# Two transformer layers written out in the program of every engine instead of a loop with a counter in a register

## The chip, the cores and the metric

The kernel runs on one core of one Trainium2 chip. Times are device microseconds (us) of one execution. A core has five engines with a program each: TensorE (PE; its weight loads are listed apart as PEld), VectorE (DVE), ScalarE (ACT), GpSimd (POOL) and SyncE (SP), which here only starts transfers. The engines run side by side and meet at semaphores. Each reads its own stream of instructions, and the blocks of these streams are brought by DMA, on queues of their own.

## What is computed

The reference has two blocks, one behind the other, on 256 tokens of width 1024. The first block (one layer: gated mixing, a small attention, neighbourhood attention, then a mixture of 64 experts) isn't touched by the change. The second block has two layers of the same form:

```python
def second_block(x, w_in, w_branch_sb, w_branch_moba, w_out, ln_mix_g, ln_mix_b,
              w_ffn_gate, w_ffn_up, w_ffn_down, ln_ffn_g, ln_ffn_b):
    for l in range(DEPTH_2):
        mix = hybrid_mixer(x, w_in[l], w_branch_sb[l], w_branch_moba[l], w_out[l])
        x = layer_norm_2(DEEPNORM_ALPHA * x + mix, ln_mix_g[l], ln_mix_b[l])
        ffn = swiglu_2(x, w_ffn_gate[l], w_ffn_up[l], w_ffn_down[l])
        x = layer_norm_2(DEEPNORM_ALPHA * x + ffn, ln_ffn_g[l], ln_ffn_b[l])
    return x
```

`DEPTH_2` is 2. `hybrid_mixer` projects x to queries, keys, values and gates, runs two attentions of 8 heads each, and merges them; `swiglu_2` has a hidden width of 2816. All is in float32.

## The kernel before

The program of each engine is one function in `build` (SP at line 638, POOL at 774, PE at 835, ACT at 1457, DVE at 1747), written by hand in the order in which the engine shall work. Nothing is scheduled by a compiler: an engine takes its instructions in order, and waits on semaphores where a line says so.

The second block is written once on each engine, as the body of a loop that the engine itself runs: `sp.Fori(0, L2)` at line 762, `pool.Fori` at 828, `pe.Fori` at 1290, `act.Fori` at 1597, `dve.Fori` at 2202. The counter `layer` is in a register. So what a wait waits for depends on a register: `wait_full`, `wait_bank`, `wait_out` (lines 558 to 568), `wait_weights` (585) and `wait_split` (592) compute `n + layer * per` on the engine ahead of most waits, and DVE does it for its waits on itself too (`settle`, line 1760). At the end of the body the engine adds one to the counter, compares, and jumps back to the head of the body. The loops of the engines aren't tied together by a barrier. One engine meets another only at the semaphores of the work.

The work in a layer, as far as it is spoken of below:

- Weights come from memory into a ring of 9 slots of 1 MB (`weight_ring`), started by SP at line 683 as slots come free. SP is ahead of the others: it starts the first nine loads of a layer while the last products of the layer before still run.
- PE multiplies in a form in which each operand is held as a high and a low part. ACT makes the high part of a weight unit (`high`, line 1606, 128x2048), DVE the low part (`low`, line 2232), which counts `split_ready`; PE waits for that in `wait_split`.
- A layer ends with `layer_norm` on DVE (lines 2209 to 2225), tile 0 and then tile 1 of x. For its root it needs ACT (line 1744, 128x1). DVE's line 2225 writes the new x.
- A layer begins with PE turning x: `turn_tile(("l_xT",), x, t, layer)`, line 840, four groups of four 128x128. The fourth group needs the bank of the first one back. ACT writes the high part of each group (line 1611), DVE the low part (2239), which gives the bank back. Ahead of that ACT makes the high parts of the units `("qs", 0)` and `("qs", 1)`, and DVE the low part of the first. With all four groups turned PE begins the projections at line 1286.
- The two heavy stages behind that: projections and attentions (lines 1273, 1286, 1315, 1341), and the feed-forward part (lines 1446 and 1426).

The lines of a loop body's head, on ACT:

```python
            with act.Fori(0, L2) as layer:
                ...
                high("l_in", "qs", 0)
                high("l_in", "qs", 1)
                turned_high("l_xT")
```

## Time and profile before

| | us |
|---|---|
| runs of the kernel before, median of 3 | 1749.34 (1748.9 to 1750.45) |
| the profiled execution, its own time | 1753.3 |
| its span (first to last record) | 1751.3 |
| begin of the first layer's projections on PE (line 1286) | 936.72 |
| begin of the second layer's projections on PE (line 1286) | 1350.23 |
| end of the last product of the first layer on PE | about 1330.2 |

The profiled execution took 3.96 us longer than the median of the unprofiled runs, and its span is 2.0 us shorter than its own time. Sums are made against the profiled execution and then carried over to the median by that distance. Times inside the trace are us from the start of the span. "Issue" in the chain of work is time in which the engine waited for no semaphore that the profile shows. A "q" behind an engine's name (ACTq) means its sequencer, which takes the register, branch and semaphore instructions; these aren't counted as busy time.

### The profile page before, as it was taken

To read this page: it belongs to the slowest core of one execution; us is meant where nothing else is said; L and a number is where in the kernel's file an instruction comes from. 1 tells how busy PE (TensorE), PEld (TensorE's weight loads), DVE (VectorE), ACT (ScalarE), POOL (GpSimd) and SP (SyncE) were. 2 spreads that over 40 slices of the span, in tenths; PEclk is the share of its full clock that TensorE was granted. 3 is DMA by queue.
4 is the path that set the end of the run, shared out by engine and by line. 5 is a ranking of instruction groups with operands and counts; after the bars stand their busy time and mean duration, and the time that the engine had idled before them with its cause. 6 is when DMAs were issued, how large, how long until landed. Compare 5 with 4: busy or idle time off the path is not lost.

```text
span 1751.3 us, 22473 instructions
## 1 busy us (share of the span) xinstructions
PE 1644.5 (94%) x8908; PEld 1130.2 (65%) x8909; DVE 791.5 (45%) x1161; ACT 564.1 (32%) x800; POOL 40.8 (2%) x49
## 2 busy tenths in 40 slices
PE   4999999989999999999996999899996999989998
PEld 2745545456444444445446777799995887789997
DVE  3117933143222222222226765755445585765454
ACT  2013430021111111111113666444332465634341
POOL 0410010000000000000000000000000000000000
PEclk9999999999999999999997999999997999989999
DMA  9944874651999999999972435545444444545550
GB/s 357 275 139 150 307 260 155 233 200 69 421 421 421 421 421 421 422 421 421 421 303 107 160 129 193 173 139 198 164 168 146 145 145 145 193 144 181 180 168 25
DMA packets 148300, 418.66 MB, mean 239 GB/s; under 512 B 6960, under 2 KB 55104, under 8 KB 123168
## 3 DMA queue, kind: packets, MB, share of 16 engines
q1 hardware_dynamic: 134688, 335.15, 51.7%
q10 hardware_dynamic: 8784, 63.97, 8.8%
q0 software_dynamic: 4720, 18.03, 3.4%
q8 instruction: 76, 1.25, 0.3%
q14 instruction: 32, 0.26, 0.0%
HBM read 416.07 MB, written 2.95 MB: 239 GB/s over the span
## 4 chain that ended last, share of the span: by engine, by line
PE 88%; DVE 5%; issue 3%; ACT 2%; SPq 1%; DMA 1%; DVEq 0%; ACTq 0%
PE bank L1446 15%; PE bank L1172 13%; PE bank L1273 13%; PE bank L871 9%; PE bank L1183 7%; PE bank L1426 6%; PE bank L1154 4%; PE bank L1193 3%; PE bank L840 3%; PE bank L1286 3%; PE bank L1010 3%; PE bank L884 2%; SPq L683 1%; DVE ring_low L2232 1%; PE bank L1117 1%
## 5 line engine op out<-in xcount | busy, mean ns | idle before, releaser
L2232 DVE TENSOR_TENSOR ring_low<-weight_ring,high_ring 128x2048 fp32r<-128x2048 f32 x94 | 211.6, 2287 | 64.1 <-ACT high_ring L1606 63.4
L1172 PE MATMUL bank<-weight_ring,arena 128*64 128x512 f32 x800 | 232.5, 593 | 1.8 <-issue 1.1
L1273 PE MATMUL bank<-high_ring,split 128*128 128x512 f32 x640 | 209.8, 402 | 0.0
L1446 PE MATMUL bank<-split,high_ring 128*128 128x256 f32 x1088 | 199.4, 285 | 3.1 <-issue 3.1
L1446 PE MATMUL bank<-split,ring_low 128*128 128x256 f32 x704 | 200.9, 285 | 0.0
L1606 ACT ACTIVATE high_ring<-weight_ring 128x2048 fp32r<-128x2048 f32 x94 | 175.2, 1903 | 22.8 <-issue 10.2
L1446 PEld LDWEIGHTS bank<-split,high_ring 128*128 128x128 f32 x1088 | 172.4, 193 | 4.6 <-issue 3.9
L1172 PEld LDWEIGHTS bank<-weight_ring,arena 128*64 128x64 f32 x800 | 75.9, 137 | 148.5 <-issue 148.3
L871 PE MATMUL bank<-weight_ring,arena 128*128 128x512 f32 (+1 forms) x416 | 165.0, 557 | 4.0 <-ACT arena L1485 3.2
L1273 PE MATMUL bank<-ring_low,split 128*128 128x512 f32 x384 | 154.6, 403 | 0.0
L1273 PEld LDWEIGHTS bank<-high_ring,split 128*128 128x128 f32 x640 | 123.0, 192 | 32.8 <-issue 3.3
L1446 PEld LDWEIGHTS bank<-split,ring_low 128*128 128x128 f32 x704 | 135.4, 192 | 0.0
L871 PEld LDWEIGHTS bank<-weight_ring,arena 128*128 128x128 f32 x416 | 78.7, 194 | 86.8 <-issue 82.6
L1183 PE MATMUL bank<-weight_ring,arena 128*64 128x512 f32 x400 | 120.5, 598 | 0.7 <-DVE arena L2084 0.7
L1172 PE MATMUL bank<-arena 128*64 128x512 f32 x256 | 112.8, 593 | 0.0
L2141 DVE SCALAR_TENSOR_TENSOR arena<-bank,cols,arena 128x256 f32<-128x256 f32 x33 | 16.0, 484 | 195.2 <-ACT arena L1571 195.2
L2156 DVE TENSOR_TENSOR split<-bank,split 128x512 fp32r<-128x512 f32 x66 | 45.6, 691 | 125.9 <-ACT split L1578 125.9
L1578 ACT ACTIVATE split<-bank 128x512 fp32r<-128x512 f32 x66 | 39.4, 597 | 146.0 <-PE bank L1183 146.0
L840 PE MATMUL bank<-const,arena 128*128 128x128 f32 (+1 forms) x514 | 73.5, 282 | 12.3 <-DVE arena L2013 4.4
L1154 PEld LDWEIGHTS bank<-routed 128*128 128x128 f32 x544 | 66.7, 190 | 27.4 <-issue 27.4
L1273 PEld LDWEIGHTS bank<-ring_low,split 128*128 128x128 f32 x384 | 73.6, 192 | 15.0
L1571 ACT ACTIVATE arena<-bank 128x256 f32<-128x256 f32 x33 | 12.7, 384 | 211.1 <-PE bank L1172 211.1
(289 smaller groups left out, 2336.1 us busy)
## 6 DMA issues: line engine op xcount, KB each, us to landing
weight_ring<-in_w_in SPq DMA_DIRECT2D x62, 1024.0 KB, 7.7
weight_ring<-in_w_e_gate SPq DMA_DIRECT2D x49, 1024.0 KB, 9.0
weight_ring<-in_w_e_up SPq DMA_DIRECT2D x49, 1024.0 KB, 12.9
weight_ring<-in_w_e_down ACTq DMA_DIRECT2D x46, 1024.0 KB, 9.9
weight_ring<-in_w_ada SPq DMA_DIRECT2D x24, 1024.0 KB, 13.6
weight_ring<-in_w_ffn_gate SPq DMA_DIRECT2D x22, 1024.0 KB, 5.5
weight_ring<-in_w_ffn_up SPq DMA_DIRECT2D x22, 1024.0 KB, 7.9
weight_ring<-in_w_ffn_down SPq DMA_DIRECT2D x22, 1024.0 KB, 5.5
```

The costliest lines, as they stand in the source:

```text
L840: return nc.tensor.transpose(dst, src, k("ident")[0:m, 0:m])
L871: last = mm(bank(key)[:, 0:cols_], left[:, n, t * P:(t + 1) * P], wv[:, j, :], start=(n == 0), stop=(n == kts * len(units_) - 1))
L1010: last = mm(bank((name, n, t))[:, :], hT[:, 0, kt, t * P:(t + 1) * P], w(weights, 4, CHUNK)[:, kt % 4, :], start=(kt == 0), stop=(kt == KT ...
L1154: last = mm(down_banks[j][:, s_ * QUAD * CAP:s_ * QUAD * CAP + n], h2s[:, part, t, kt, :], onehot[:, q % 2, t, 0:n], start=(t == 0 and par ...
L1172: last = mm(hidden_bank[side * CAP:(side + 1) * CAP, :].rearrange("p (j n) -> p j n", n=FF), xgT[:, p // 2 % 2, kt, at:at + CAP], hidden_u ...
L1183: last = mm(down_banks[n][side * CAP:(side + 1) * CAP, :], hidT[:, p % 2, at:at + CAP], down_unit(e % DOWN_UNITS)[:, f, n * CHUNK:(n + 1) ...
L1193: last = mm(y_bank(n, t)[:, :], sent[:, p % 3, t * P:(t + 1) * P], ys[:, part, n * CHUNK:(n + 1) * CHUNK], start=False, stop=(p == PAIRS a ...
L1273: last = mm(bank(key)[:, :], left[:, a_, n, t * P:(t + 1) * P], wv[b_][:, j, :], start=(n == 0 and i == 0), stop=(n == kts * len(units_) - ...
L1426: last = mm(bank(key)[:, :], fh[:, (2 * d + f) % 4, a_, t * P:(t + 1) * P], wv[b_][:, f, n * CHUNK:(n + 1) * CHUNK], start=(d == 0 and f = ...
L1446: last = mm(bank(key)[:, j * S:(j + 1) * S], wv[a_][:, kt, f * P:(f + 1) * P], xs[:, b_, kt, :], start=(kt == 0 and i == 0), stop=(kt == K ...
L1606: A(upper(key), ring[:, units.place[key][0], :], ACT.Copy).then_inc(sem("high_ready"), 1)
L2232: V.tensor_tensor(lower(key), ring[:, units.place[key][0], :], upper(key), ALU.subtract)\
```

## The change

All five loops become loops of the program that writes the kernel: `layer` is now the number 0 or 1, so each engine's stream holds the body twice, one behind the other, without a jump. Every value that was computed from the register becomes a constant in the wait, and the address of a layer's weights a constant in the transfer. The counting of DVE's own steps (`DVE_STEPS_PER_LAYER`) is no longer needed. The other differences are of this kind.

```diff
-            with sp.Fori(0, L2) as layer:
+            for layer in range(L2):
...
-            with pool.Fori(0, L2) as layer:
+            for layer in range(L2):
...
-            with pe.Fori(0, L2) as layer:
+            for layer in range(L2):
...
-            with act.Fori(0, L2) as layer:
+            for layer in range(L2):
...
-            def settle(it=None):
-
-                dve.wait_ge(own, count[0] if it is None else count[0] + it * count[2])
+            def settle():
+
+                dve.wait_ge(own, count[0])
...
-            before = count[0]
-            count[2] = DVE_STEPS_PER_LAYER
-            with dve.Fori(0, L2) as layer:
+            for layer in range(L2):
```

The transfers, matrix products and operations on tiles are the same in number and order on all five engines (2354 products a layer on PE, 271 operations on DVE, 212 on ACT). What goes are the instructions in between, and which ones can be seen in the order of instructions. In its rows ISA and REGISTER_ALU are register work, and the names behind "waits" are semaphores: `bank_fullN` and `bank_freeN` tell that a bank of PE's results was written or read, `weights_landedN` that a slot of the ring was filled.

ACT before, the head of the loop body and (behind the dots) its end:

```order
L1597 UNCONDITIONAL_BRANCH
L1597 ISA
L1606 ACTIVATE high_ring<-weight_ring 128x2048 [waits weights_landed2]
L1606 ACTIVATE high_ring<-weight_ring 128x2048 [waits weights_landed3]
...
L1744 ACTIVATE cols<-cols 128x1 [waits l_var] x2
L1597 REGISTER_ALU
L1597 COMPARE_AND_BRANCH
L390 UNCONDITIONAL_BRANCH
```

ACT now, where the first layer ends and the second begins (line 1742 is 1744 of before, 1604 is 1606, 1609 is 1611):

```order
L1742 ACT_TABLE_LOAD
L1742 ACTIVATE cols<-cols 128x1 [waits l_var] x2
L1604 ACTIVATE high_ring<-weight_ring 128x2048 [waits weights_landed2]
L1604 ACTIVATE high_ring<-weight_ring 128x2048 [waits weights_landed3]
L1609 ACTIVATE split<-bank 128x4x128 [waits bank_full0]
L1609 ACTIVATE split<-bank 128x4x128 [waits bank_full1]
```

Between the root of the layer norm and the first high part nothing is left: the addition to the counter, the comparison with its jump and the register work at the head are gone.

DVE before, the end of the body (2225 writes x):

```order
L2223 RECIPROCAL cols<-cols 128x1 [waits l_root]
L1760 REGISTER_ALU
L2225 SCALAR_TENSOR_TENSOR x<-x,cols,arena 128x1024 [waits vector_step]
L2227 REGISTER_ALU
L2202 REGISTER_ALU [waits x_new]
L2202 COMPARE_AND_BRANCH
```

DVE now, at the same place and into the second layer (2221 is 2225 of before, 2228 is 2232, 2235 is 2239):

```order
L2219 RECIPROCAL cols<-cols 128x1 [waits l_root]
L2221 SCALAR_TENSOR_TENSOR x<-x,cols,arena 128x1024 [waits vector_step]
L2228 TENSOR_TENSOR ring_low<-weight_ring,high_ring 128x2048 [waits high_ready,x_new]
L2235 TENSOR_TENSOR split<-bank,split 128x4x128 [waits turned_high] x4
```

The low part of the first unit now stands right behind the last write of x.

PE before, from the last turn of x to the first projection, and the end of the body:

```order
L840 MATMUL bank<-const,x 128x128 x3
L568 REGISTER_ALU [waits bank_free0]
L568 REGISTER_ALU [waits bank_free1]
L568 REGISTER_ALU [waits bank_free2]
L558 ISA [waits bank_free0]
L592 ISA [waits bank_free5]
L1286 MATMUL bank<-split,high_ring 128x256 [waits split_ready]
...
L1426 MATMUL bank<-high_ring,split 128x512
L1290 REGISTER_ALU
L1290 COMPARE_AND_BRANCH
```

PE now, the same two places (838 is 840 of before, 1284 is 1286, 1424 is 1426):

```order
L1424 MATMUL bank<-high_ring,split 128x512
L838 MATMUL bank<-const,x 128x128 [waits bank_free0,x_new]
L838 MATMUL bank<-const,x 128x128 x3
...
L838 MATMUL bank<-const,x 128x128 x3
L1284 MATMUL bank<-split,high_ring 128x256 [waits bank_free0,bank_free5,bank_free2,split_ready,bank_free1]
```

The waits moved from the register instructions onto the matrix product behind them, and the jump is gone.

## Rows read from the trace of the kernel before

**Rows 1.** The page: busy time of each engine, and the chain by engine.

```profile
PE 1644.5 (94%) x8908; PEld 1130.2 (65%) x8909; DVE 791.5 (45%) x1161; ACT 564.1 (32%) x800; POOL 40.8 (2%) x49
...
PE 88%; DVE 5%; issue 3%; ACT 2%; SPq 1%; DMA 1%; DVEq 0%; ACTq 0%
```

**Rows 2.** Stretches: us, then busy us of PE, PEld, DVE, ACT, POOL, clock, DMA.

```profile
936.70:1140.90 204.20, 191.98 (x1068) 158.06 (x1068) 136.94 (x174) 114.69 (x146) 2.10 (x4) 0.96 0.45 155
1140.90:1329.85 188.95, 188.94 (x1320) 177.14 (x1320) 93.88 (x85) 72.50 (x76) 0.00 (x0) 0.98 0.48 163
1329.85:1350.20 20.35, 3.50 (x18) 2.37 (x16) 9.94 (x14) 6.88 (x8) 0.00 (x0) 0.61 0.54 201
```

**Rows 3.** The chain at the turn of the loop: start us, us, what.

```profile
1332.44 0.04 ACT cols L1744
...
1332.57 5.68 issue
1338.25 0.06 ACTq L1597
1338.31 4.26 issue
```

**Rows 4.** The same stretch, order of time, ACT and DVE: start, us, instruction, [idle before].

```profile
1342.57 3.71 ACT L1606 ACTIVATE high_ring<-weight_ring 128x2048 fp32r<-128x2048 f32 x2 [9.92 <-issue]
1344.51 2.29 DVE L2232 TENSOR_TENSOR ring_low<-weight_ring,high_ring 128x2048 fp32r<-128x2048 f32 x1 [9.51 <-ACT high_ring L1606]
...
1350.23 0.79 PE L1286 MATMUL bank<-split,high_ring 128*128 128x256 f32 x2 [1.58 <-DVE split L2239]
```

**Rows 5.** DVE and PE ahead of that.

```profile
1333.71 1.28 DVE L2225 SCALAR_TENSOR_TENSOR x<-x,cols,arena 128x1024 f32<-128x1024 f32 x1
...
1335.13 1.11 PE L840 MATMUL bank<-const,x 128*128 128x128 f32 x4 [4.00 <-DVE x L2225]
```

**Rows 6.** Entry of the first layer, in order of time.

```profile
928.54 3.71 ACT L1606 ACTIVATE high_ring<-weight_ring 128x2048 fp32r<-128x2048 f32 x2 [0.26 <-issue]
...
929.55 1.29 DVE L2195 SCALAR_TENSOR_TENSOR x<-x,cols,arena 128x1024 f32<-128x1024 f32 x1
...
931.07 2.29 DVE L2232 TENSOR_TENSOR ring_low<-weight_ring,high_ring 128x2048 fp32r<-128x2048 f32 x1 [0.23 <-DVE x L2195]
...
936.72 0.79 PE L1286 MATMUL bank<-split,high_ring 128*128 128x256 f32 x2 [1.58 <-DVE split L2239]
```

**Rows 7.** Loop instructions of DVE (line 2202): ns min/median/max, first and last start.

```profile
L2202 DVEq FUSED_REGOPS  x2: 63/63/63, 931.0 to 1340.8; - x2
L2202 DVEq COMPARE_BRANCH  x2: 55/56/56, 1335.1 to 1748.4; - x2
```

**Rows 8.** Loop instructions of PE (line 1290), same columns.

```profile
L1290 PEldq FUSED_REGOPS  x2: 50/52/53, 918.9 to 1329.5; - x2
```

**Rows 9.** DMA queues that carry instructions, 1331 to 1345.

```profile
q14 instruction: 5, 0.04, 0.9%
```

**Rows 10.** The same queue, 936 to 1326 (first layer).

```profile
q14 instruction: 8, 0.07, 0.0%
```

**Rows 11.** SP's starts of the second layer's loads, 1300 to 1325, merged: start, us.

```profile
1302.33 18.01 SPq L683 DMA_DIRECT2D weight_ring<-in_w_in  x5
```

**Rows 12.** Those nine loads: time from start to landing.

```profile
DMA to landing us min/median/max: 5.0/6.3/10.1
```

**Rows 13.** Waits of ACT for nothing that the profile shows: us, times, longest.

```profile
ACT high_ring L1606 <- issue: 10.2, 2, 9.9
```

**Rows 14.** PE alone in short stretches: us, busy us, granted clock, DMA share, GB/s.

```profile
936.70:941.80 5.10, 5.08 (x24) 0.50 0.01 3
...
1335.10:1336.30 1.20, 1.11 (x4) 0.50 1.05 406
...
1350.20:1354.70 4.50, 4.47 (x21) 0.50 0.01 4
```

**Rows 15.** The chain between DVE's line 2408 and PE's line 840.

```profile
1104.03 0.04 issue
```

More of the change, by code:

```diff
@@ L382 @@
 LAYER_KEYS = ("l_in", "bs", "bm", "l_wo", "fg", "fu", "fd")
-DVE_STEPS_PER_LAYER = 80
 def build(nc, a):
@@ L1750, in _ @@
             own = sem("vector_step")
-            count = [0, 0, 0]
+            count = [0]
             def step(ins, it=0):
@@ L2212, in layer_norm @@
                             step(V.bn_stats(small[:, 40 + 6 * n:46 + 6 * n], x[:, t, c]))
-                        settle(layer)
+                        settle()
                         dve.sem_inc(sem("stats_read"), 1)
                         step(V.bn_aggr(lnm[:, 2 * t:2 * t + 2], small[:, 40:52]))
-                        settle(layer)
+                        settle()
                         V.tensor_scalar(lnv[:, t:t + 1], lnm[:, 2 * t + 1:2 * t + 2], LN_EPS, None, ALU.add)\
@@ L2223, in layer_norm @@
                         step(V.reciprocal(lnv[:, 2 + t:3 + t], lnv[:, 2 + t:3 + t]))
-                        settle(layer)
+                        settle()
                         V.scalar_tensor_tensor(out=x[:, t, :], in0=x[:, t, :], scalar=lnv[:, 2 + t:3 + t],
@@ L2273, in rotate @@
                         step(V.tensor_tensor(tmp[j], src, table(name), ALU.mult))
-                    settle(layer)
+                    settle()
                     step(V.tensor_tensor(x1, tmp[0], tmp[1], ALU.subtract))
@@ L2302, in stick_b @@
                     step(V.scalar_tensor_tensor(out=e_, in0=z, scalar=0.0, in1=e_, op0=ALU.max, op1=ALU.add))
-                    settle(layer)
+                    settle()
                     diag = heads_of(e_, nh)[:, :, keys - P:keys]
                     step(V.tensor_tensor(diag, diag, k("past01").unsqueeze(1).to_broadcast([P, nh, P]), ALU.mult))
-                    settle(layer)
+                    settle()
                     if p:
@@ L2311, in stick_b @@
                         step(V.tensor_tensor_scan(r_[:, back], e_[:, back], k("zeros")[:, 0:keys], 0.0, ALU.add, ALU.add))
-                    settle(layer)
+                    settle()
                     out(V.tensor_tensor(r_, z, r_, ALU.subtract), ("sc", p, side))
@@ L2326, in block_max @@
                     step(V.tensor_tensor(diag, diag, k("future").unsqueeze(1).to_broadcast([P, nh, P]), ALU.add))
-                    settle(layer)
+                    settle()
                     hh = t * H2 + 2 * fs[0] + side
@@ L2330, in block_max @@
                     step(V.tensor_reduce(most, heads_of(bank(key)[:, :], nh), AX_X, ALU.max))
-                    settle(layer)
+                    settle()
                     V.tensor_scalar(most, most, -1.0, None, ALU.mult).then_inc(sem("mb_max"), 1)
@@ L2393, in _ @@
                         normalise(0)
-                settle(layer)
+                settle()
                 def gated(b, name, n, t):
@@ L2448, in _ @@
                 layer_norm("fd", ln[:, 2, :], ln[:, 3, :], 1)
-            assert count[0] - before == DVE_STEPS_PER_LAYER, count[0] - before
 def kernel(**inputs):
```

## The prediction

> **What bounds the kernel now.** I read the page first: PE is busy 94% of the span and carries 88% of the chain that ended last [rows 1]. So only stretches in which PE stands still can give much. A table of stretches finds them. In the feed-forward part of the first layer PE is busy 188.94 of 188.95 us: whatever register work its sequencer does there is hidden, and taking it out gives nothing. In the attention part PE is busy 191.98 of 204.20 us, so 12.2 us are open there. Between the layers, from 1329.85 to 1350.20, it is busy 3.50 of 20.35 us [rows 2]. The change touches just that place, so I read the chain of waits there, then the same stretch in order of time, and set it against the entry of the first layer, where the same instructions run without a jump ahead of them.
>
> **The jump between the layers.** ACT's last work of the first layer is the root at 1332.44. Behind its jump it waits 5.68 us for nothing that the profile shows, does one register instruction at 1338.25, and waits another 4.26 us [rows 3]. Its first high part starts at 1342.57, after 9.92 us idle [rows 4]. DVE jumps at 1335.1 and does its first register instruction, which waits for no semaphore, at 1340.8: 5.7 us as well [rows 7]. Two engines with nothing in common but the jump stand still equally long, and on the queue that carries instructions 5 packets move in these 14 us, against 8 in the 390 us of the first layer [rows 9, 10]. I read this as the code at the loop's head being brought anew, twice in a row on ACT. The loads' queues are full in this stretch (the second of the short stretches with PE alone shows a DMA share of 1.05 [rows 14]), which would make a fetch slow. PE jumps too, but its register work at the head is done at 1329.5 [rows 8] and its first turn waits for x until then anyway; SP is ahead. Only ACT and, behind it, DVE cost anything.
>
> The Trainium skill has a rule for this ("Runtime: NRT & Kernel Launch", Instruction fetch mechanics): code is brought in blocks ahead of use, in sequence, and a taken jump out of the blocks held must wait for a fetch; crossing a block in straight code is mostly hidden. By that rule, which the packets on the instruction queue agree with, the whole wait goes. The Trainium skill also gives a price for a comparison with a jump, about 108 ns ("Advanced Engine Details and Errata", Control Flow Timing); by that figure alone, an estimate, the jumps of five engines would be worth half a microsecond, and the sum nearly nothing. On the jump itself the trace is even lower, 55 ns on DVE; the 5.7 us lie behind it [rows 7].
>
> **What is late next.** With the jump gone, the second layer begins as the first one did. There DVE ends its last write of x at 929.55 + 1.29 = 930.84, starts the low part at 931.07 and PE starts the projections at 936.72: 5.88 us from x to PE. ACT's two high parts start at 928.54, 2.30 us ahead of the end of x, and take 3.71 us [rows 6]. In the second layer the end of x is 1333.71 + 1.28 = 1334.99 [rows 5], and ACT is free at 1342.57 - 9.92 = 1332.65, so its high parts start between 1332.7 and 1332.9 (0.26 us was the gap at the entry, part of it the loop's own register work): 2.1 to 2.3 us ahead of x, as at the entry. Are its weights there? The first five loads were started by 1302.33 + 18.01 = 1320.3 [rows 11], and none of the nine took over 10.1 us [rows 12], so all four units that are split before the projections have landed by 1330.4. So PE starts at 1334.99 + 5.88 = 1340.87 in place of 1350.23 [rows 4]: **9.36 us** less. That's less than ACT's 9.92, because x on DVE is late next. All that follows (a layer of 413.5 us, then the end) hangs on PE and moves along.
>
> **The loop's entry.** The gap between x and the low part in the first layer is 0.23 us and holds DVE's move into the counter and its head [rows 6, 7]. A handover in which nothing else is done takes 0.04 us [rows 15]. This happens once at the entry, and once within the 5.88 us that I took over for the second layer: 0.19 us each, at most 0.38 us together, at least 0 if the gap was DVE's own wait for its write. I take **0.3 us**.
>
> **The register work inside a layer.** 159 register rows a layer on PE, 199 on DVE and 94 on ACT go. Their durations are 32 ns or more on PE and 40 on DVE, but they are done ahead while the engine works on something earlier; where PE never stops they are free [rows 2]. They show only where the sequencer has just been let go by a wait that such an instruction itself carries, as before line 1286 (five register rows with waits). PE's projections start 0.22 us after DVE's last part of x there, line 1446 0.20 us after it, line 1315 0.10 us, against 0.04 us for a handover without such work [rows 15]. Over two layers this gives (0.18 + 0.16 + 0.06) x 2 = 0.8 us at most, and 0 at least: the product now carries five waits, and a chain of waits takes time too. A nearer row doesn't exist, so I take the middle, **0.4 us**. On DVE and ACT such places hide in the 12.2 us that PE stands still in a layer; if a tenth of that were register work there, it would be 2.4 us more over two layers. I keep that for the range.
>
> **Clock.** PE's clock is granted at half (1.2 GHz) behind the idle stretch, in 936.70 to 941.80 and in 1350.20 to 1354.70, and already at 1335.1, after 4.0 us of idling [rows 5, 14]. After the change PE stands still from 1336.2 to about 1340.9 but for one short group of turns. That follows directly on the half clock, so I expect the same half clock at the start and no gain. The slow start was 5.1 us long in one layer and 4.5 us in the other; half of it is lost, so the difference is worth 0.3 us either way. If the clock were full at once, 4.5 / 2 = 2.2 us more would be gained.
>
> **Sum.** 9.36 + 0.3 + 0.4 = 10.1 us. The profiled execution of 1753.3 us becomes 1743.2, its span 1741.2. The median of before lies 3.96 us below the profiled one, so the median becomes **1739.3 us**, 0.58% faster.
>
> **Rivals.**
>
> *A fetch stays.* The straight code has a block's end near the layers' border, and the fetch is still late because the loads fill the queues until about 1340. Then one of the two waits stays, the longer or the shorter: ACT's high parts start 4.26 or 5.68 us late, x on DVE hides nothing of it, and the sum is 10.1 - 4.3 = 5.8 or 10.1 - 5.7 = 4.4 us: 1743.5 to 1744.9. For it: blocks must still be crossed. Against it: ACT had two waits of this kind in all, 9.9 and 0.3 us [rows 13], though it crossed blocks all through the kernel, also where the loads filled the queues. Chance 6%.
>
> *The wait isn't the jump.* What ACT waits for is the transfers (its weights, or a queue that is full until 1340), and the straight program waits at the same place until 1342.5. Then only the small terms count, 0 to 0.7 us: 1748.6 to 1749.3. For it: ACT's wait ends about when the queues empty. Against it: the weights landed before 1331 [rows 11, 12], and DVE's register instruction needs none. Chance 3%.
>
> *Slower: the second body's code comes late.* In the loop the second layer runs from addresses that were run before; now all of it is new. The fetch of a block is 4.3 us, if it isn't ahead, and on the queue that served ACT and DVE at the jump the first layer took 8 packets [rows 10]. Each that is late on the path costs 4.3 us, less its cover. This outweighs the 10.1 us from the third one on; with five of the eight it is 21.5 - 10.1 = 11.4 us slower, 1760.7. The first pass through the body speaks against it: it too was new code, and ACT's only other wait there was 0.3 us [rows 13]. Chance 3%.
>
> *More than forecast.* The full clock at once (2.2 us), or register work showing on DVE and ACT (2.4 us). 1736.9 to 1737.1 by either, 1734.7 by both. Chance 12%, most of it by one alone.
>
> **How the numbers follow.** My forecast has 76%, with 1738.9 to 1740.0 from its own small terms (0.38 + 0.8 or 0 in place of 0.7) and 0.3 us either way from the clock. The range of 1736.6 to 1742.8 holds it, the cases of one more gain, and the spread of the runs of before (1748.9 to 1750.45, thus 0.5 us below and 1.1 us above the median). Outside lie a fetch that stays, no effect and slower (12%), and some of the larger gains. About 0.2%, 3.5 us, is what a measurement of this kernel can tell from no change. All cases with the jump as cause, also the fetch that stays in part, are beyond that: 94% faster. Same 3%, slower 3%.
>
> **What would show it.** Behind ACT's last root of the first layer, in order of time, the high part should start within 0.3 us, and the issue row of 9.9 us should be gone from ACT's waits. PE's first projection of the second layer should start 5.7 to 5.9 us after the last write of x, with half clock for some 5 us. The queue that carries instructions should show 0 to 2 packets there in place of 5. A layer should take 413 us from projection to projection minus what the border gave, and PE's idle time inside the attention part should fall by less than 0.5 us. I would be wrong if ACT still idles for 4 us or more at the border, if new issue waits appear in the second layer, or if PE's idle time in the attention part fell by more than 1 us a layer.

## The result and the profile after

| | us |
|---|---|
| runs of the kernel before, median of 14 | 1750.27 (1748.15 to 1752.08) |
| runs of the changed kernel, median of 14 | 1744.40 (1737.28 to 1747.53) |
| ratio, with its 95% interval | 0.9966 (0.9957 to 0.9975): 5.9 us less, by the interval 4.4 to 7.5 |
| forecast | 1739.3 (1736.6 to 1742.8) |
| profiled execution of the changed kernel, its own time and its span | 1743.34 and 1740.5 |

The direction came true, the size didn't: 10.1 us were forecast, 5.9 came. The page of the changed kernel, the lines that answer to [rows 1]:

```profile
span 1740.5 us, 21303 instructions
...
PE 1646.6 (95%) x8908; PEld 1131.1 (65%) x8909; DVE 792.8 (46%) x1161; ACT 564.2 (32%) x800; POOL 40.9 (2%) x49
...
PE 88%; DVE 7%; ACT 2%; SPq 1%; issue 1%; DMA 1%; DVEq 0%; ACTq 0%
```

"Issue" has fallen from 3% to 1% of the chain. But PE is busy 2.1 us *longer* than before with the same 8908 products (1646.6 against 1644.5 us, and 1643.7 in a second profile of the kernel before): that is the first sign of what the forecast had missed.

The turn from the first to the second layer in order of time (answers to [rows 4, 5]; start, us, instruction, [idle before]):

```profile
1328.83 3.70 ACT L1604 ACTIVATE high_ring<-weight_ring 128x2048 fp32r<-128x2048 f32 x2
...
1329.99 1.29 DVE L2221 SCALAR_TENSOR_TENSOR x<-x,cols,arena 128x1024 f32<-128x1024 f32 x1
...
1331.31 2.29 DVE L2228 TENSOR_TENSOR ring_low<-weight_ring,high_ring 128x2048 fp32r<-128x2048 f32 x1
...
1337.10 0.77 PE L1284 MATMUL bank<-split,high_ring 128*128 128x256 f32 x2 [1.72 <-DVE split L2235]
```

The last root of ACT starts at 1328.72, and the high part stands 0.11 us behind it, without a wait, where it had waited 9.92 us. DVE goes from x into the low part within 0.03 us. From the end of x (1331.28) to PE's projections it is 5.82 us; before it was 1350.23 - 1334.99 = 15.24 us. That is 9.42 us less at this place, and 9.36 were forecast. On q14, the instruction queue of [rows 9], one packet moves from 1326 to 1341 where five had, and from 905 to 1326 six.

So the border between the layers gave all that it should, and the rest of the kernel took a part back. The next table cuts the profiled executions at PE's first projection of each layer (us; "loops again" is a second profile of the unchanged kernel, "straight again" one of the changed):

| | first layer's projections | from there to the second's | of it, end of x to projections | second's projections to the end |
|---|---|---|---|---|
| before | 936.72 | 413.51 | 15.24 | 401.07 |
| loops again | 932.65 | 412.61 | 14.83 | 400.94 |
| changed | 932.80 | 404.30 | 5.82 | 403.40 |
| straight again | 934.43 | 404.72 | 5.84 | 403.35 |

Two things stand in it. The execution of before that I had built the sum on was 4 us late *ahead* of the layers, which isn't the change: against "loops again" the changed kernel's span is 5.7 us shorter, just as the medians say. And from the second layer's projections on, where nothing waits for a jump, the changed kernel takes 2.4 us longer (403.40 - 400.94), in both pairs of profiles. Two later kernels in which PE waits about as briefly as before take as long there, so these 2.4 us aren't a mark of PE's longer waits alone. The first layer, too, is 0.2 to 1.1 us longer up to the end of x.

Where those 2.4 us lie is shown by PE's granted clock behind short waits. The lines show four stretches of 7 us, one behind the first product of the attention scores (before: line 1315) and one behind the wait of the next line (1341) in each layer; us, busy us, granted clock, DMA share, GB/s. Of the kernel before:

```profile
974.70:981.70 7.00, 7.00 (x41) 0.76 0.82 296
1036.10:1043.10 7.00, 6.98 (x35) 0.76 0.37 139
1388.00:1395.00 7.00, 7.00 (x41) 0.76 0.82 294
1449.60:1456.60 7.00, 7.00 (x35) 0.76 0.35 133
```

Of the changed kernel:

```profile
971.00:978.00 7.00, 7.00 (x41) 0.76 0.78 293
1032.60:1039.60 7.00, 6.97 (x35) 0.76 0.32 119
1374.70:1381.70 7.00, 7.00 (x35) 0.51 0.77 291
1437.80:1444.80 7.00, 7.00 (x31) 0.62 0.33 124
```

The second kernel has its first two stretches as before and its last two at a lower clock. The second profiles agree: "loops again" has 0.76 four times, "straight again" 0.76, 0.76, 0.52 and 0.61. A mean of 0.76 is 3.4 us at half clock (1.2 GHz) and the rest at full; 0.51 to 0.62 means that it was half for some 5.3 to 6.9 of the 7 us (the longest such stretches in the clock's records are 6.8 us). In the second layer of the changed kernel both stretches are longer, by 3.4 us each at most, and half of what is longer is lost: (0.25 + 0.14) x 7 = 2.7 us less clock, an estimate, against the 2.4 us that the layer took more. It isn't an exact account: PE's longer waits, of which the experiments tell, add some 0.6 us to it, and the first projections have 1.0 us less of half clock than in "loops again". PE is busy all through these windows; nothing waits there any more. The products merely run slower.

### The profile page after: what moved, and what is told of

Same layout as the page of the kernel before. It is cut to its first block, busy times and chain, and to the rows that moved or that the text cites. A ratio compares the mean times of both kernels' runs of the same rounds, so it can differ in the third digit from the quotient of the medians.

```text
span 1740.5 us, 21303 instructions
## 1 busy us (share of the span) xinstructions
PE 1646.6 (95%) x8908; PEld 1131.1 (65%) x8909; DVE 792.8 (46%) x1161; ACT 564.2 (32%) x800; POOL 40.9 (2%) x49
## 4 chain that ended last, share of the span: by engine, by line
PE 88%; DVE 7%; ACT 2%; SPq 1%; issue 1%; DMA 1%; DVEq 0%; ACTq 0%
PE bank L1444 15%; PE bank L1170 13%; PE bank L1271 13%; PE bank L869 9%; PE bank L1181 7%; PE bank L1424 6%; PE bank L1152 4%; PE bank L1191 4%; PE bank L838 3%; PE bank L1284 3%; PE bank L1008 3%; PE bank L882 2%; DVE ring_low L2228 2%; SPq L681 1%; PE bank L1115 1%
## 5 line engine op out<-in xcount | busy, mean ns | idle before, releaser
L838 PEld LDWEIGHTS bank<-const,arena 128*128 128x128 f32 (+1 forms) x514 | 60.7, 153 | 31.6 <-issue 15.2
```

The source lines that it names most:

```text
L838: return nc.tensor.transpose(dst, src, k("ident")[0:m, 0:m])
```

## Experiments

### Both kernels again, and one engine at a time

First the question which engine's jump counts. Both kernels stood beside ones in which ACT alone, or DVE alone, has its two layers written out.

> The kernel before, once more, with the span and clock of every execution. Theory G (the gain at the border is as read from the rows, 9.2 us in the profiled pair, and part of it is given back by the clock of PE): the executions spread over 1748 to 1752 us, the mean clock of most is 0.968 to 0.970, and the trace again shows a single half-clock stretch of about 20 us at the border. Theory P (the first profiled execution was an unusual one, and the stall at the border is usually shorter): the new trace shows less than 9.9 us of idle time on ACT at the border, some 6 us.

> The changed kernel, once more. Both theories: no idle time of ACT at the border. Theory G: the distance between the two starts of line 1284 is again 404 us, and the executions differ by the half-clock stretches in the second layer: those with a mean clock of 0.970 or more take under 1743.5 us, those with 0.968 or less over 1744.5. Theory P: the distance is 404 us too, but the time doesn't follow the clock.

The kernel before gave 1750.98 against 1750.08 of itself (ratio 1.0004, 0.9995 to 1.0013), the changed one 1744.28, ratio 0.9959 (0.9947 to 0.9970). Both repeat, and so does the pair of waits on ACT: 5.32 and 4.22 us in "loops again". What was expected of the single executions by their mean clock didn't hold: three at a clock of 0.970 took 1744.3 to 1745.1 us, not under 1743.5.

```diff
-            with act.Fori(0, L2) as layer:
+            for layer in range(L2):
```

> Only ACT's two layers are written out; DVE, PE, SP and POOL keep their loops. If the jump of each engine costs by itself: ACT's high parts start about 0.1 us after its root, DVE's first register instruction still comes 5.7 us after its jump, and its low part about 6 us or, with a second fetch as on ACT, up to 10 us after the last write of x. PE's first projection then stands 11.6 to 15.6 us after the end of x in place of 5.8 (changed) and 15.2 (before): 0 to 3.6 us gained against before. If ACT's jump alone were the cost, the whole 9.4 us would be gained.

1748.28, ratio 0.9992 (0.9983 to 1.0001): hardly 2 us, and by the interval not told from nothing, though the border is 3.3 us shorter. ACT's high part now starts at 1331.18, but DVE is next. Its chain, start, us, what:

```profile
1333.74 0.06 DVEq L2202
1333.79 6.05 issue
1339.84 0.06 DVEq L2202
1339.91 0.05 issue
1339.95 0.07 DVE ring_low L2232
```

DVE's jump has a fetch of 6.05 us of its own, one where ACT has two, and with ACT's gone it is the bound (from x to the projections 11.98 us).

> Only DVE's two layers are written out. ACT's jump stays, with 9.9 us of idle time, and DVE waits for its high parts: the first projection stands 15.2 us after the end of x as before, and the time is that of before within 1 us. Rival (the two engines' fetches share one queue and hold each other up): ACT's idle time falls below 9 us, since DVE's fetches are gone.

1750.06, ratio 1.0001 (0.9992 to 1.0010): nothing. ACT still idles 9.68 us and covers DVE wholly. So neither engine alone brings the gain; it is in the two together. The packets on q14 go with the jumps: around the border five in the kernel before, two with ACT written out (DVE's are left), three with DVE written out (ACT's), none with both.

### ACT and DVE, with PE's loop kept

> ACT and DVE are written out, PE, SP and POOL keep their loops. If only the jumps of ACT and DVE cost: PE's first projection of the second layer stands 5.8 to 6.0 us after the end of x, the distance between the two starts of line 1284 is 404 to 405 us, and the time is that of the changed kernel within 1 us (about 1744.5 us, ratio 0.9965). If the register work on PE counted too (0.8 us forecast at most), it would be up to 0.8 us slower than the changed kernel. If PE's jump costs (its code comes 3.4 us later), its turn of tile 0 comes late, which is hidden until 3.9 us.

```diff
-            with act.Fori(0, L2) as layer:
+            for layer in range(L2):
...
-            with dve.Fori(0, L2) as layer:
+            for layer in range(L2):
```

1740.34 (1737.16 to 1743.04), ratio 0.9941 (0.9926 to 0.9956): **10.0 us** less, and 4 us less than the changed kernel. From x to the projections 5.68 us, and from the second projections to the end 400.07 us. That misses the expectation, which was the time of the changed kernel within 1 us, and it was the turning point: the forecast's 10.1 us are all there when PE keeps its loop. One thing in this profile is better than before: behind the first scores the clock doesn't fall at all, in either layer:

```profile
971.50:978.50 7.00, 7.00 (x48) 1.00 0.79 296
...
1374.20:1381.20 7.00, 6.97 (x48) 1.00 0.81 296
```

### The fetch waits behind the loads

If the wait at the jump is a fetch behind the loads of SP, it should shrink with the loops kept once the loads aren't under way. SP holds back the fourth of its nine loads, and all behind it, until x is turned:

```diff
                 for i in range(RING):
+                    if i == 3:
+                        wait_full(sp, ("l_xT", 3), layer)
```

> The kernel before with its loops, but SP holds the loads from the fourth unit of a layer on until PE has turned the last group of x, so that no weights move while ACT and DVE jump. Theory F (a fetch of code is slow because it stands in line with the loads): ACT's two waits of 5.3 to 5.7 and 4.2 us shrink to under 3 us each, its idle time at the border to under 6 us, and PE starts 3 us or more earlier; the time falls by 2 to 4 us, if the later loads are still in time. Rival (the fetch takes as long on idle queues): ACT's idle time stays 9.5 to 9.9 us and the time that of before or above.

1742.53, ratio 0.9957 (0.9944 to 0.9970): 7.8 us less without any loop undone, where 2 to 4 were expected. From x to the projections it is 10.03 us, about 5 less than before; the rest of the gain isn't at the border, and in this profile the last of the four half-clock stretches is missing. The chain at the turn, as in [rows 3]:

```profile
1327.90 0.05 ACTq L1599
1327.96 2.57 issue
1330.52 0.06 ACTq L1599
1330.58 2.17 issue
1332.75 0.09 ACT high_ring L1608
```

Both waits are still there but about half as long (2.57 and 2.17 in place of 5.68 and 4.26 us), with five packets on the instruction queue as before. So there are two causes in one wait: some 2.2 to 2.6 us stay with the queues nearly free, and 2 to 3 us more come from the loads. The Trainium skill ("Runtime: NRT & Kernel Launch", Instruction fetch mechanics) says that a taken jump to code not held must wait for it to be brought. The trace agrees, and shows two waits in a row on ACT with packets on the instruction queue.

### What PE's own loop is worth

```diff
-            with pe.Fori(0, L2) as layer:
+            for layer in range(L2):
```

> Only PE's two layers are written out, the other engines keep their loops. Theory W (a product with five or six constant waits starts later behind its last wait than one whose waits sit on register instructions: 1.72 to 1.83 us of idle time ahead of lines 1286, 1315 and 1446 in place of 1.55): 0.5 us a layer slower in plain time, and up to 3 us more where the longer wait lets the clock fall for longer. So 1 to 4 us slower than before, with ACT's 9.9 us at the border as before. Rival (PE's form of waiting is worth nothing, the low time of the kernel with PE in a loop was chance): the time of before within 1 us, and idle times of 1.55 us at these lines.

1754.93 (1751.89 to 1756.28), ratio 1.0025 (1.0015 to 1.0035): **4.4 us slower** than the kernel before, with PE's layers as the only difference. At the border it gains nothing: 15.26 us from x to the projections. What PE waited for, from 930 on: us in total, times, longest. The kernel before:

```profile
PE bank L1286 <- DVE split L2239: 3.2, 2, 1.6
PE bank L1446 <- issue: 3.1, 2, 1.5
PE bank L1315 <- DVE arena L2260: 3.1, 2, 1.5
```

With PE alone written out:

```profile
PE bank L1315 <- DVE arena L2260: 3.6, 2, 1.8
PE bank L1286 <- DVE split L2239: 3.4, 2, 1.7
PE bank L1446 <- DVE split L2239: 3.4, 2, 1.7
```

Each handover that carries five or six waits on one product is longer in straight code, not shorter: 0.2 + 0.3 + 0.5 = 1.0 us for the two layers in these rows. The sequencer's rows tell why. PE's instructions of `wait_split` in the changed kernel (count: ns min/median/max, first and last start):

```profile
L590 PEldq EVENT_SEMAPHORE  x106: 51/51/273, 932.7 to 1720.6; - x106
```

The same of the kernel before:

```profile
L592 PEldq ALU_OP  x120: 32/32/32, 936.8 to 1734.1; - x120
L592 PEldq EVENT_SEMAPHORE  x32: 51/51/51, 942.8 to 1536.2; - x32
```

Many of the waits on a constant go out as an instruction of their own of 51 ns; in the loop there are fewer of these (32 for 106), and most of what `wait_split` puts on the sequencer takes 32 ns. In total that is the same, about 5.5 us in either kernel. What counts is how many stand between the event that is awaited and the product. Ahead of the projections three event-semaphore instructions follow each other 0.11 us apart in the changed kernel, and the product starts 0.35 us after DVE's last part; before there were two register instructions, and it was 0.22 us. Ahead of the scores there are three where there was nothing.

But 1 us isn't 4.4. The clock has the rest; with PE alone written out, the four stretches of above:

```profile
970.70:977.70 7.00, 6.96 (x35) 0.53 0.80 295
1033.90:1040.90 7.00, 7.00 (x31) 0.60 0.35 131
1386.90:1393.90 7.00, 7.00 (x36) 0.55 0.78 296
1450.10:1457.10 7.00, 7.00 (x30) 0.59 0.36 136
```

Here all of them are long ones, in both layers. (0.23 + 0.16 + 0.21 + 0.17) x 7 = 5.4 us of clock less than before. With the 1.0 us of waits that makes 6.4 us, which is what this profiled execution takes longer than "loops again" from the first projections on (819.97 against 813.55 us). It is more than the 4.4 us of the medians, so the executions presumably don't all have four long ones.

The counterpart, all written out but PE:

> Written out on ACT, DVE, SP and POOL; only PE keeps its loop. Theory W: the time of the kernel with only ACT and DVE written out, 1740.3 us within 1.5 us, 4 us under the changed kernel, with idle times of 1.55 us ahead of the three products. Rival 1 (SP written out is what costs): 1744 us, as the changed kernel. Rival 2 (chance): anything between.

1740.95, ratio 0.9948 (0.9934 to 0.9962): 9.5 us less, as expected; PE's waits are 1.54 to 1.58 us as in the loop. But the long stretches aren't tied to straight code on PE. This profile has them in its second layer, and none behind the first scores of the first:

```profile
970.40:977.40 7.00, 6.97 (x48) 1.00 0.80 295
1031.20:1038.20 7.00, 7.00 (x35) 0.76 0.32 120
1372.80:1379.80 7.00, 6.96 (x35) 0.54 0.81 298
1436.00:1443.00 7.00, 7.00 (x31) 0.59 0.32 119
```

From the second projections to the end it takes 403.6 us, as long as the changed kernel. A single profile doesn't tell what PE's form of waiting costs; the executions together have to.

### The change with PE's waits in another order

If the length of the chain of waits is the cause, the changed kernel should get the loss back when PE takes the waits that are long met ahead of the one that is late, so that one is left on the product. The cut for the projections (scores and the feed-forward product likewise):

```diff
+                wait_bank(pe, ("qs", 0), layer)
+                wait_split(pe, ("l_in", "qs", 0), layer)
```

> The changed kernel, with the waits ahead of the first product of the projections, of the scores and of the feed-forward part in another order: the ones that have long been met stand first, the one on DVE's last part last. Theory W, if the waits are worked off in the order of the program: the product starts some 0.1 to 0.2 us earlier behind DVE's last part (idle 1.55 or less ahead of the first projection in place of 1.72), 0.5 us less a layer, and the time comes down to 1740 to 1743 us. If the order in the program doesn't decide: 1.72 us as before, and 1744 us.

1741.23, ratio 0.9942 (0.9928 to 0.9955): 9.2 us less by the medians, 10 by the ratio, and within what was expected. PE's waits are 1.50, 1.59 to 1.62 and 1.50 us. So PE written out isn't bad in itself; what costs is the waits that stand on the product behind the event that is awaited. In its profiled execution the two stretches of the second layer are still long (0.55 and 0.60), those of the first short, and from the second projections on it takes 403.6 us too.

The mean granted clock of every execution is on record, and it settles more than single profiles do. (1 - clock) x span is the clock that wasn't granted. It is compared here only between kernels with the same border, as standing still at half clock counts in it too; the standard errors of the clock's means are 0.5 to 1.2 us, and 1.7 us for the kernel with ACT and DVE written out.

| | executions | clock not granted, mean us | time, mean us |
|---|---|---|---|
| before | 13 | 53.4 | 1750.4 |
| PE alone written out | 9 | 58.2 | 1754.7 |
| changed | 23 | 52.9 | 1743.9 |
| ACT and DVE written out | 6 | 48.4 | 1740.2 |
| all but PE written out | 5 | 49.8 | 1741.5 |
| changed, waits in the other order | 5 | 49.7 | 1740.7 |

The first two differ by 4.8 us of clock and 4.3 us of time; the changed kernel and the three below it by 3.1 to 4.5 us of clock and 2.4 to 3.7 us of time. Within the noise the clock accounts for all that PE's longer waits cost, and little is left for their plain length.

The opposite, and at which wait: PE's sequencer takes four needless steps, once ahead of the scores alone, once ahead of the projections and the feed-forward product alone. Both start from the kernel in which all but PE is written out. The cut shows the first:

```diff
+                    for _ in range(4 if p == 0 else 0):
+                        pe.sem_inc(sem("idle_steps"), 1)
```

> The kernel in which only PE keeps its loop (1740.95 us), with four increments of a semaphore that nobody reads put on PE between the last wait and the first product of the scores (line 1313), some 0.2 us, twice in the program. Theory S (what PE written out costs is the longer wait ahead of the scores, 1.75 to 1.83 us in place of 1.55, behind which the clock falls for longer or more often): 2 to 4 us slower, 1743 to 1745 us, with 6.8 us half-clock stretches there. If that wait is not the one: 0.4 us slower, 1741.3 us.

> The same, but with the four increments ahead of the first projection and of the first product of the feed-forward part (lines 1284 and 1444), four places in the program. PE has stood still for 5 us and more around these, and the clock is at half already: theory S gives 0.8 us of plain time and nothing more, 1741.8 us. Rival (a longer wait anywhere costs through the clock): 1743 to 1745 us.

Ahead of the scores: 1742.00 (1740.42 to 1745.02), ratio 0.9953, PE waits 2.00 and 1.92 us, all four stretches are long in the profile. Ahead of the others: 1740.43 (1734.75 to 1740.96), ratio 0.9945, though PE's waits are 0.7 us longer ahead of the projections and 0.5 us ahead of the feed-forward product. By the medians that is 7.5 and 9.0 us less than before, against 9.5 for the same kernel without the steps. The wait ahead of the scores costs more than the others, but only 1.05 us where 2 to 4 were expected, 1742.0 is nearer to the 1741.3 us that stood for "not this wait", and the intervals overlap (0.9941 to 0.9966 and 0.9932 to 0.9958). The profiled execution with four long stretches is also the slowest of its six. That the wait ahead of the scores alone makes the loss isn't borne out.

### Is it a matter of when the wait falls?

Three useless additions on DVE at the second layer's start, computed beside the rest, move everything behind them by 2.2 us:

```diff
+                if layer == 1:
+                    for _ in range(3):
+                        step(V.tensor_tensor(inverse, const[:, 0:CHUNK], const[:, CHUNK:2 * CHUNK], ALU.add))
+                        settle()
```

> The changed kernel with 2.1 us of useless work put on the path at the border of the layers (three additions of constants on DVE, each waited for, ahead of the low part of the first unit). Theory C (the changed kernel gives back 2.35 us because PE's clock stays low longer behind two short waits of the second layer, and this depends on when these waits come): with the border moved by 2.1 us the distance between the starts of line 1284 is 406.5 us, the waits fall as they did in the kernel before, the two half-clock stretches are 3.4 us and not 6.8, the way from there to the end is 401.0 us in place of 403.4, and the useless work costs nothing: the time is that of the changed kernel within 1 us. Theory R (straight code or constants in the waits cost 2.35 us in the second layer): the rest stays 403.4 us and the kernel is 2.1 us slower than the changed one, 1746.5 us.

1744.53, ratio 0.9961 (0.9948 to 0.9974): the same as the changed kernel, though 2.2 us were put on its path (8.01 us from x to the projections). That was expected. The rest of the second layer took 401.43 us in place of 403.40, and its scores' stretch was short, while this time the first layer, which the edit doesn't touch, had a long one. PE alone in the two:

```profile
971.10:978.10 7.00, 7.00 (x36) 0.55 0.77 289
...
1380.30:1387.30 7.00, 6.98 (x41) 0.76 0.77 289
```

So the same wait of the same program may be followed by 3.4 or by 6.8 us at half clock, depending on when it falls. PE's longer waits meet the long form more often. In the kept traces without useless products at the scores there are 12 waits of 1.73 to 2.00 us ahead of the first scores: 7 were followed by 6.8 us at half clock and 5 by 3.4. Of 18 waits of 1.47 to 1.62 us, 2 were followed by 6.8 us, 12 by 3.4 and 4 by none. In the clock's records the form goes with the moment at which the clock fell. Where it fell 0.25 to 0.73 us after the product had started, it stayed at half for 6.8 us, in all nine cases; where it fell 0.84 us or more after it, for 3.4 us, in all 17. What sets that moment no run shows.

### Keeping the clock up

The last test of that reading: if clock is what is lost, products that nobody reads, put into PE's waits, should win it back. They write to a bank that is free then.

```diff
+            def warm(n):
+                for _ in range(n):
+                    mm(psum[7][:, 0:S], k("ones"), k("zeros"), start=True, stop=True)
```

First in the changed kernel at the border of the second layer alone (15, 7 and 7 of them in its three waits):

> The changed kernel, with PE kept busy in its three waits at the border: 15, 7 and 7 products of constants (128x128 by 128x256, float32) into a bank that nobody reads then. Theory C: the clock stays full through the border, the first projections of the second layer run at full clock at once, and 2.0 to 2.6 us are gained on the changed kernel; the two later half-clock stretches may change too, so that the gain is 2 to 5 us (1739.5 to 1742.5). If the filling is longer than the waits, the distance from the end of x to the projections grows beyond 5.8 us by as much. Rival (the half clock behind the border has another cause than PE's standing still): the projections still begin at half clock, and the time is that of the changed kernel.

1739.84, ratio 0.9942 (0.9928 to 0.9956): 4.5 us less than the changed kernel, within the 2 to 5 expected, though the filling is too long (9.17 us from x to the projections in place of 5.82). PE alone at the border and behind it:

```profile
1331.00:1337.00 6.00, 6.00 (x31) 1.00 0.99 369
1340.00:1346.00 6.00, 6.00 (x50) 1.00 0.00 0
```

The clock is full. The gain isn't all from here, as the two later stretches of this profile are short ones too (3.4 us). In the changed kernel, all engines (busy us of PE, PEld, DVE, ACT, POOL, then clock), the same place has

```profile
1331.30:1337.10 5.80, 2.23 (x9) 1.46 (x9) 5.15 (x6) 4.37 (x6) 0.00 (x0) 0.50 0.94 352
1337.10:1341.60 4.50, 4.50 (x24) 4.50 (x25) 4.50 (x3) 2.51 (x2) 0.00 (x0) 0.59 0.01 4
```

that is, half clock in the turns and over most of the first projections.

Then fitted fillings at each wait of both layers (22 ahead of the first layer, 8 and 3 and 3 around the turns of x, 3 ahead of the scores, 8 and 3 at the layer norm), once with the better order of waits and once without:

> The kernel with the waits in another order, and useless products of constants in PE's waits: 22 ahead of the first turn, 3 between its last two groups and 3 behind, 8, 3 and 3 at the border, 3 ahead of the scores, 8 and 3 at the layer norm inside each layer. At 0.44 us a product (line 1290 of the kernel with a warm border) each filling is shorter than its wait. Theory C: PE's clock stays full through all these waits, the half-clock stretches of 20, 10, 10 and 10 us around them go, each worth half of the part in which PE works (2 to 2.9 us in four places), and the short ones at the scores too: 8 to 12 us under the changed kernel, 1732 to 1737 us. If the filling isn't dense enough, the clock falls all the same and the time is 1743 us.

> The changed kernel with the waits as they are, and PE filled with useless products in its waits as in the kernel that had both (1728.1 us). If the longer chain of waits costs mainly through the clock, it costs here only what it is in plain time, as the clock is kept up: 0.3 to 1.0 us above 1728.1, so 1728.4 to 1729.1 us. If it costs 3 us by itself: 1731 us.

With the order: **1728.08** (1725.25 to 1730.38), ratio 0.9870 (0.9855 to 0.9885), 22.4 us less than before, under the 1732 to 1737 us expected, and the best kernel of this study. Without it: 1729.26 (1727.93 to 1733.35; 1728.4 to 1729.1 expected), ratio 0.9886 (0.9871 to 0.9901). In the profiled executions the mean granted clock rises from 0.968 (before) and 0.970 (changed) to 0.987, and all time at half clock falls from 115 and 109 us to 47. The two fillings also say what the order of the waits is worth with the clock kept up: 1.2 us by the medians and 2.8 by the ratios, where without filling it is 3.2 and 4.2 us. That agrees with a plain cost of about 1.2 us and a rest through the clock, but each of these differences is uncertain by about 3 us, so it doesn't prove the split.

## Why the prediction was wrong, point by point

- **What bounds the kernel, and the jump between the layers: right.** Jumps of ACT and DVE, 9.9 and 5.7 us: the runs with one engine alone (1.8 and 0 us), with both (10.0 us) and with the queues kept free (7.8 us) show the cause, and that the loads make the fetch slow. PE's jump costs nothing at the border either: with PE alone written out it is 15.26 us from x to the projections, as before. SP's doesn't show: 10.0 us less with SP and POOL in loops, 9.5 with them written out.
- **What is late next: right at its place, 9.36 us forecast and 9.42 measured** (9.0 against "loops again"). "5.7 to 5.9 us after the last write of x" came as 5.82, the instruction queue has one packet, no issue wait is left on ACT. What failed is its last sentence: "All that follows hangs on PE and moves along." It moved along, and the changed kernel then took 2.4 us more.
- **The loop's entry, 0.3 us: too large.** The 5.88 us from x to PE at the first layer's entry are 932.80 - 926.99 = 5.81 now: 0.07 us. The gap in front of the low part is gone, but PE's own wait at the end is 0.14 us longer and eats it.
- **The register work inside a layer, -0.4 us: the step that failed.** I had both ends of it at a gain or at nothing, and wrote that "a chain of waits takes time too" without letting that go below nothing. Straight code makes PE's three critical handovers longer by 0.14 + 0.2 to 0.3 + 0.17 us, some 0.5 to 0.6 us a layer, 1.0 to 1.2 us more in place of 0.4 less. The rows of the sequencer before had the needed hint: its event-semaphore rows take 51 ns, its register rows 32, and the order of instructions now shows five waits on one product.
- **Clock: the other step that failed.** I asked what the half clock does at the border, and there it came as forecast (0.50 ahead of the projections, 0.59 over the first 4.5 us of them). I never asked which other waits of PE stand close to it. PE has three handovers of about 1.5 us in each layer, and two places of each layer were followed by half clock already before; the four windows above could have been read then. Together with the term before it this is 4.4 us, by PE alone written out, and 10.0 - 4.4 = 5.6 us is the measured result within 0.3. By the clock on record in all executions, most or all of these 4.4 us are clock.
- **The baseline.** The carry-over of 3.96 us from the profiled execution to the median rested on one execution, which was above every one of the 14 in the table. With more runs of before the median is 0.9 us higher. Of the 5.1 us between forecast and result, 0.9 are this and 4.2 the size.
- **The rivals.** A fetch that stays (1743.5 to 1744.9) held the number that came, by a wholly different mechanism: ACT has no issue wait left. Whoever looks at the time alone would have called it confirmed, by luck. The rivals "the wait isn't the jump" and "the second body's code comes late" didn't show. The side on which I was missing a rival was "the written-out PE is slower".

What is open: what sets the moment at which the clock falls, and with it whether a wait is followed by 3.4 us at half clock, by 6.8 or by none; and whether one of PE's waits makes most of the loss, as the two runs with needless steps don't tell. The split of the loss is bounded, not exact: the waits are 1.0 to 1.2 us longer in single profiles, and over all executions the clock accounts for the whole loss within 1 to 2 us.

## What to carry to other kernels

A loop on the engines costs where its jump is uncovered, and only there: look for an issue wait behind the jump on each engine, compare the longest with the next longest, and write out those whose wait is bare (here ACT and DVE together, 10.0 us) or keep transfers off the queues around the jump (7.8 us here, about 5 of them at the border). Writing out the engine that bounds the kernel is another change with another price: put the waits that are long met ahead of the last work, so that the product that everyone waits for carries the one late wait alone. And price each short wait of PE with the clock that follows it, not with its length: filling such waits with useless products gave more here (some 13 to 15 us by the medians) than the whole border did.

## What the runs showed of the hardware

- Behind the jump back to the loop's head an engine waited 2.2 to 2.6 us at a time with the DMA queues nearly free, and 4.2 to 6.1 us behind loads of some 400 GB/s. ACT did so twice in a row at one jump (three packets on q14), DVE once (two packets). PE's row of the jump lasted 3.4 us there, hidden behind its wait for x.
- Waits of PE of 1.5 to 2.7 us between two busy stretches were followed by 6.8 us at half clock, by 3.4 or by none. Ahead of the first scores it was 6.8 us behind 7 of 12 waits of 1.73 us and more, and behind 2 of 18 of 1.62 us and less. With 2.2 us more work on the path the median stayed the same, and in the profile the half-clock stretches had moved from the second layer to the first.
- A useless product is two passes of 128x256 and takes PE 0.44 us (15 of them 6.64 us), so a filling can be fitted to a wait to within half a microsecond.
- Five or six waits on constants on one product made PE's handover 0.14 to 0.3 us longer than the register code did (51 ns an event-semaphore row against 32 ns a register row). With the ones that are long met taken first it was 1.50 to 1.62 us, as short as in the loop.
